# Two of four token tiles go through every expert densely, the other two stay gathered

## The chip, the cores and the metric

One of the cores of a Trainium2 chip runs the whole program. The metric is device time in microseconds (us) of one execution. A core has TensorE (PE; its weight loads are PEld), VectorE (DVE), ScalarE (ACT), GpSimd (POOL), which also issues the gathers, and SyncE (SP), which issues all other transfers. Sixteen DMA engines move data between HBM and the on-chip memory (SBUF); TensorE writes to PSUM, which has eight banks of 128 x 512 f32.

## The reference

Two layers over 512 tokens of width 1024. Each is a block of attention, which the change leaves alone, and a retrieval from 16384 experts, cut here to what it computes:

```python
qry = (hf @ w_q).reshape(t, 8, 2, 128)
sc = einsum('thcd,hcnd->thcn', qry, sub_keys)         # 128 scores for each of 16 lists
s1, i1 = top_k(sc[:, :, 0], 16); s2, i2 = top_k(sc[:, :, 1], 16)
cand = s1[..., :, None] + s2[..., None, :]            # 256 sums for each of 8 heads
best, sel = top_k(cand, 16)
eidx = take(i1 * 128 + i2, sel)                       # 8 x 16 experts of each token
gate = softmax(best)
u = take(u_tab, eidx); a = gelu(einsum('chkd,cd->chk', u, xc))
out = einsum('chk,chkd->cd', gate * a, take(v_tab, eidx))
```

`u_tab` and `v_tab` have 16384 rows of 1024 f32 in each layer, 67.1 MB each. Everything is f32.

## The kernel before

Tokens lie in four tiles of 128, one token per partition. After attention a tile's projected queries are multiplied by the sub-keys (`key_scores`, L636), VectorE finds the two top-16 lists, the best 16 sums and the experts' numbers in 21 steps (`route_steps`, L1242 to L1308), ScalarE takes the exponential and VectorE scales it to gates.

**A row** here is one of the 128 chosen experts of every token of a tile, so there are 512 rows in a layer. For each, GpSimd issues one gather (L454) of 128 x 8 KB: the expert's `u` and `v` side by side, for each token its own. VectorE multiplies `u` with the token's H and sums (the dot, L1418). ScalarE takes gelu (L939), scales it by the gate (L945) and writes a diagonal 128 x 128 matrix of these weights (L951). TensorE multiplies the diagonal with `v` in two pieces of 512 columns, summed in PSUM over a tile's 128 rows (L746). 24 of the first 96 rows are added by VectorE instead (`add_row`, L1349, `on_dve`). A ring of six buffers, eight from the second tile on, takes the gathers; a gather waits until its buffer's last row has been used.

The order is written out by hand, by row: `before_row` (VectorE) and `after_row` (TensorE, ScalarE) put other work between the rows. Tile 0's rows have beside them the rest of the output projection and norms, the queries of the other three tiles (`queries_part`, L665, one quarter behind each of rows 22 to 85), and the 21 steps for tile 1 from row 94 on, one a row. Later tiles have the steps for the next tile, one at every fourth row. A semaphore counts what each engine has done (`dot_done`, `w_done`, `diag_ready`, `row_used`, `row_added`).

An f32 matmul stands in the trace as two MATMUL instructions with a weight load each; an order of instructions, as quoted below, has it once.

## Time and profile before

| | |
|---|---|
| runs, median of 3 | 3477.59 us (3471.19 to 3479.91) |
| the profiled execution | 3473.44 us, its span 3471.6 us |
| TensorE / VectorE / ScalarE / GpSimd busy | 82% / 59% / 35% / 33% |
| DMA | 1145.98 MB, 330 GB/s over the span |
| TensorE's granted clock, mean | 0.969 |

The span splits into about 370 us ahead of the first layer's rows, its rows until 1736 us, the second layer's attention until 2091 us, and its rows until 3453 us. A busy share is an average over these; what a stage costs is read from the engine or transfer that the others wait for in it. Start to start of two instructions on one engine, and not the duration of one, says how fast a stream of them runs, since they overlap.

### The profile page before, as it was taken

What the parts mean: (1) busy time and instruction counts of PE and PEld (TensorE: products, weight loads), DVE (VectorE), ACT (ScalarE), POOL (GpSimd) and SP (SyncE); (2) the same over time, 40 slices, a digit from 0 to 9 for tenths busy, and PEclk for the clock granted to TensorE, in tenths of its full rate; (3) what the DMA queues carried; (4) which work ended last, traced back from release to release, by engine and by line L of the source; (5) the groups of instructions that cost most, each with busy time, mean ns of one, the idle gap of its engine ahead of it and who ended that gap; (6) DMA issues with size and microseconds to landing.
All of it is one profiled execution on the core that took longest, in us unless ns stands there. A gap on an engine that the chain in (4) does not pass through costs nothing.

```text
span 3471.6 us, 27972 instructions
## 1 busy us (share of the span) xinstructions
...
## 2 busy tenths in 40 slices
...
GB/s 171 79 49 31 201 404 419 341 343 421 421 421 421 420 421 421 421 421 421 382 110 79 49 37 256 413 415 310 378 421 421 421 421 419 421 422 421 421 421 314
DMA packets 166280, 1145.98 MB, mean 330 GB/s; under 512 B 21360, under 2 KB 21872, under 8 KB 33520
## 3 DMA queue, kind: packets, MB, share of 16 engines
q0 software_dynamic: 147456, 1073.81, 75.4%
q1 hardware_dynamic: 18672, 70.40, 5.3%
...
HBM read 1142.03 MB, written 2.10 MB: 330 GB/s over the span
## 4 chain that ended last, share of the span: by engine, by line
DMA 46%; PE 31%; DVE 14%; ACT 4%; issue 2%; DVEq 1%; SPq 1%; POOL 1%; ACTq 0%; POOLq 0%
DMA WB<-in_peer_uv_dram,SH 23%; DMA HT<-in_peer_uv_dram,SH 15%; PE BK L746 12%; PE BK L494 5%; DMA QK<-in_peer_uv_dram,SH 5%; DVE WB L1418 3%; PE BK L590 3%; DMA SH<-in_peer_uv_dram,SH 3%; PE BK L569 3%; PE BK L628 2%; PE BK L646 2%; ACT SH L951 1%; DVE HT L1418 1%; PE BK L577 1%; ACT SH L945 1%
## 5 line engine op out<-in xcount | busy, mean ns | idle before, releaser
L746 PE MATMUL BK<-WB,SH 128*128 128x512 f32 x2032 | 1026.8, 637 | 317.0 <-ACT SH L951 316.1
L454 POOL DMA_INDIRECT WB<-in_peer_uv_dram,SH x556 | 599.2, 1078 | 1448.5 <-PE BK L746 773.9
L1418 DVE CUSTOM_DVE_ANT_0 WB<-WB,H 128x1024 f32<-128x1024 f32 x556 | 676.3, 1222 | 453.1 <-DMA WB<-in_peer_uv_dram,SH 453.0
L939 ACT ACTIVATE SH<-SH 128x1 f32<-128x1 f32 x1024 | 207.5, 203 | 1607.5 <-DVE SH L1418 1606.9
L746 PEld LDWEIGHTS BK<-WB,SH 128*128 128x128 f32 x2032 | 370.3, 197 | 941.9 <-ACT SH L951 638.0
L746 PE MATMUL BK<-HT,SH 128*128 128x512 f32 x768 | 376.3, 614 | 83.0 <-ACT SH L951 80.2
L951 ACT ACTIVATE SH<-ID,SH 128x128 f32<-128x128 f32 x976 | 391.7, 401 | 31.9
L1418 DVE CUSTOM_DVE_ANT_0 HT<-HT,H 128x1024 f32<-128x1024 f32 x192 | 235.3, 1226 | 223.6 <-DMA HT<-in_peer_uv_dram,SH 223.6
L746 PE MATMUL BK<-SH 128*128 128x512 f32 x552 | 276.8, 625 | 81.3 <-ACT SH L951 81.3
L945 ACT ACTIVATE SH<-SH 128x1 f32<-128x1 f32 x1024 | 301.5, 294 | 33.9
L746 PE MATMUL BK<-QK,SH 128*128 128x512 f32 x552 | 272.5, 617 | 49.8 <-ACT SH L951 49.5
L454 POOL DMA_INDIRECT HT<-in_peer_uv_dram,SH x192 | 209.2, 1090 | 254.8 <-PE BK L746 242.3
L1418 DVE CUSTOM_DVE_ANT_0 QK<-QK,H 128x1024 f32<-128x1024 f32 x138 | 168.9, 1224 | 153.6 <-DMA QK<-in_peer_uv_dram,SH 153.6
L1418 DVE CUSTOM_DVE_ANT_0 SH<-SH,H 128x1024 f32<-128x1024 f32 x138 | 168.9, 1224 | 150.4 <-DMA SH<-in_peer_uv_dram,SH 150.4
L746 PEld LDWEIGHTS BK<-HT,SH 128*128 128x128 f32 x768 | 132.2, 189 | 324.6 <-ACT SH L951 214.3
L494 PE MATMUL BK<-WB,HT 128*128 128x488 f32 x512 | 214.1, 580 | 12.3 <-DVE SH L974 12.3
L454 POOL DMA_INDIRECT SH<-in_peer_uv_dram,SH x138 | 154.5, 1120 | 158.6 <-PE BK L746 151.3
L454 POOL DMA_INDIRECT QK<-in_peer_uv_dram,SH x138 | 148.4, 1075 | 163.9 <-PE BK L746 144.0
L746 PEld LDWEIGHTS BK<-SH 128*128 128x128 f32 x552 | 97.4, 192 | 245.6 <-ACT SH L951 167.3
L665 PE MATMUL BK<-HT,WB 128*128 128x384 f32 x512 | 179.2, 486 | 0.0
L746 PEld LDWEIGHTS BK<-QK,SH 128*128 128x128 f32 x552 | 98.3, 192 | 208.2 <-ACT SH L951 127.5
L974 DVE COPY SH<-BK 128x512 f32<-128x512 f32 (+3 forms) x92 | 59.3, 647 | 172.0 <-PE BK L494 157.9
...
## 6 DMA issues: line engine op xcount, KB each, us to landing
WB<-in_w_q_dram SPq DMA_DIRECT2D x56, 512.0 KB, 7.7
WB<-in_w_in_dram SPq DMA_DIRECT2D x8, 1952.0 KB, 9.5
WB<-in_peer_uv_dram,SH POOLq DMA_INDIRECT x556, 14.7
...
```

The lines of the kernel that those rows point to most:

```text
L454: nc.gpsimd.indirect_dma_start(out=RING[RING_AT[n]], out_offset=None, in_=table, in_offset=bass.IndirectOffsetOnAxis(ap=IDX[t % 2][:, s:s ...
L494: ins = nc.tensor.matmul(b[:, 0:ZC], HT[:, k, t * P:(t + 1) * P], WZ[c][:, k, :], start=(k == 0), stop=(k == KD - 1))
L569: nc.tensor.matmul(BK[:, t, ks], QT[0:w, i % 2, t * P:(t + 1) * P], keys[:, ks], start=True, stop=True).then_inc(s_full, 1)
L590: ins = nc.tensor.matmul(OUT[:, t, :], PT[:, u % 3, kt * P:(kt + 1) * P], v, start=(kt == key_tiles(u)[0]), stop=(kt == key_tiles(u)[-1]))
L628: ins = nc.tensor.matmul(b, HT[:, k, t * P:(t + 1) * P], WO[:, k, n * 512:(n + 1) * 512], start=(k == 0), stop=(k == KD - 1))
L646: ins = nc.tensor.matmul(b.rearrange("p (a n) -> p a n", a=QB), HT[:, k, 0:P], WQ4[(i + WQ_FROM // 4) % (WQ_SLOTS // 4)][:, :, k, :], star ...
L665: ins = nc.tensor.matmul(b[:, 0:SEQ - P], WQ[WQ_FROM + i % QB][:, k, :], HT[:, k, P:SEQ], start=(k == 0), stop=(k == KD - 1))
L746: ins = nc.tensor.matmul(YV[t % 2][:, b, :], DIAG[:, PE_ROWS[n] % NDIAG, :], RING[RING_AT[n]][:, D + b * 512:D + (b + 1) * 512], start=(s ...
L939: nc.scalar.activation(AGELU[:, s:s + 1], ADOT[:, s:s + 1], ACT.Gelu).then_inc(gelu_done, 1)
L945: nc.scalar.activation(WGT[:, s:s + 1], AGELU[:, s:s + 1], ACT.Copy, scale=GATE[t % 2][:, s:s + 1]).then_inc(w_done, 1)
L951: nc.scalar.activation(DIAG[:, PE_ROWS[n] % NDIAG, :], ID[:], ACT.Copy, scale=WGT[:, s:s + 1]).then_inc(diag_ready, 1)
L1418: v.tensor_tensor_reduce(out=u, in0=u, in1=H[:, t, :], scale=1.0, scalar=0.0, op0=ALU.mult, op1=ALU.add, accum_out=ADOT[:, s:s + 1])\
```

## The change

In each layer tiles 0 and 1 stay gathered (`GT = 2`, 256 rows), with a ring of six buffers. Tiles 2 and 3 (256 tokens) go through all 16384 experts:

- **Gates placed** (`onehots`, `second_keys`, `gates_placed`). An expert's number is i1 * 128 + i2. For each token TensorE multiplies a one-hot matrix of i2 (slots x 128) with a one-hot matrix of i1 that carries the gates (slots x 64), which gives the token's gates over 128 x 64 experts. There are two passes of 64 values of i1, each of 64 jobs of four tokens. VectorE writes the gated matrix of every job; the other matrix is written by GpSimd in two of three jobs and by VectorE in the third. ScalarE copies the result to G, one copy for two jobs. Each matrix has two buffers, so job j waits for job j - 2.
- **Experts, streamed** (`dense_dots`, `dense_sums`, `dense_weights`). After each pass come its 32 pairs of 128-expert chunks. Per chunk: 8 matmuls of 128 x 256 (transposed `u` chunk, moving HT), gelu on ScalarE and the product with G on VectorE per pair, 4 matmuls of 512 columns with the `v` chunk, summed in banks 0 to 3 over all 128 chunks. SP loads both chunks, 512 KB each, into four buffers per table.
- Rows 0 to 73 come ahead, 8 rows during each placing of gates, and 83 in each pass's 32 pairs. From row 82 on VectorE adds all rows.
- The queries of the other tiles are put behind rows 22 to 53, two quarters a row. The steps for tiles 2 and 3 stand at rows 56 to 69, three a row, the first five steps for tile 1 at rows 70 and 71, the rest in two halves of four heads beside the pairs of the first pass.
- The rotary tables are loaded in each layer, since their room is used in between, and the next layer's first `w_in` block is loaded at the last chunk's end.

```diff
-R, R_FIRST = 8, 6
+GT, DT = 2, 2
+ROWS = GT * SLOTS
+R = 6
...
+FIRST_ROWS = 74
+OH_PER_ROW = 8
 def on_dve(n):
-    return 24 <= n < 96 and n % 3 == 0
+    return 24 <= n < 56 and n % 2 == 0 or n >= ON_PE
+def on_pool(j):
+    return j % 3 != 2
...
+                for q in range(PAIRS):
+                    if q + 3 < PAIRS:
+                        full(sp, l, ("aT", q + 1))
+                        ut_chunks(q + 3)
+                    if q + 2 < PAIRS:
+                        for c in (2 * q, 2 * q + 1):
+                            chunk_used(sp, l, c)
+                            v_chunk(c + UNITS_OF)
...
                 if l + 1 < DEPTH:
-                    full(sp, l, ("qry", HC - 1))
+                    chunk_used(sp, l, CHUNKS - 2)
                     sp.dma_start(WB[:, WZ_AT[0]:WZ_AT[0] + KD * ZC], w_in[l + 1, 0]).then_inc(ld_wz[0], 16)
...
+        def onehots_free(eng, l, p, j):
+            if j >= 2:
+                onehots_used(eng, l, p, j - 2)
+            elif p == 0:
+                freed(eng, l, ("selT", DT - 1))
+            else:
+                chunk_used(eng, l, p * PASS_CHUNKS - 1)
+        def second_keys(eng, j):
+            for m in range(OH_TOK):
+                k = OH_TOK * j + m
+                ins = eng.tensor_scalar(OH2[j % 2][:, m // 2, m % 2, :], IOT[:], I2T[:, k:k + 1], None, ALU.is_equal)
...
+                def gates_placed(p, j):
+                    name = ("G", p * PASS_JOBS + j // 2)
+                    b = begin(name) if j % 2 == 0 else BK[:, bank(name), :]
+                    pe.wait_ge(oh_dve, (l * PASSES + p) * PASS_OH + j + 1)
+                    if on_pool(j):
+                        pe.wait_ge(oh_pool, (l * PASSES + p) * POOL_OH[-1] + POOL_OH[j])
+                    for m in range(OH_TOK):
+                        at = (j % 2 * OH_TOK + m) * PASS_CHUNKS
+                        ins = nc.tensor.matmul(b[:, at:at + PASS_CHUNKS], OH2[j % 2][:, m // 2, m % 2, :], OH1[j % 2][:, m, :],
+                                               start=True, stop=True)
+                    ins.then_inc(psum_full if j % 2 else oh_used, 1)
+                def dense_dots(q):
+                    b = begin(("aT", q))
+                    for n in range(2):
+                        c = 2 * q + n
+                        pe.wait_ge(ld_u[c % UNITS_OF], (l * CHUNKS + c) // UNITS_OF * 16 + 16)
+                        for k in range(KD):
+                            ins = nc.tensor.matmul(b[:, n * DTOK:(n + 1) * DTOK], UB[c % UNITS_OF][:, k * P:(k + 1) * P],
+                                                   HT[:, k, SEQ - DTOK:SEQ], start=(k == 0), stop=(k == KD - 1))
+                    ins.then_inc(psum_full, 1)
+                def dense_sums(q):
+                    pe.wait_ge(wt_ready, l * PAIRS + q + 1)
+                    for n in range(2):
+                        c = 2 * q + n
+                        pe.wait_ge(ld_v[c % UNITS_OF], (l * CHUNKS + c) // UNITS_OF * 16 + 16)
+                        for t in range(DT):
+                            for b in range(2):
+                                ins = nc.tensor.matmul(YD[t][:, b, :], WT[q % 3][:, n, t * P:(t + 1) * P],
+                                                       VB[c % UNITS_OF][:, b * 512:(b + 1) * 512],
+                                                       start=(c == 0), stop=(c == CHUNKS - 1))
+                        ins.then_inc(v_used, 1)
...
+                for p in range(PASSES):
+                    for j in range(PASS_OH):
+                        gates_placed(p, j)
+                        n = rows_by(p, j)
+                        if j % OH_PER_ROW == OH_PER_ROW - 1 and not on_dve(n):
+                            add_row(n)
...
+                    dense_dots(first)
+                    for q in range(first, first + PASS_PAIRS):
+                        if q + 1 < first + PASS_PAIRS:
+                            dense_dots(q + 1)
+                        dense_sums(q)
...
+                    for i in range(DT):
+                        if 56 + 7 * i <= s < 63 + 7 * i:
+                            k = 3 * (s - 56 - 7 * i)
+                            run(dense[i][k:k + 3])
...
+                def dense_weights(q):
+                    freed(dve, l, ("aT", q))
+                    j = 2 * q % PASS_CHUNKS
+                    v.tensor_tensor(WT[q % 3], WT[q % 3], G[:, j:j + 2, :], ALU.mult).then_inc(wt_ready, 1)
```

On TensorE from row 22 of a layer on, before (L665 is `queries_part`, L746 a row's two products):

```order
L746 MATMUL BK<-SH 128x512 x2
L665 MATMUL BK<-HT,WB 128x384 x2
L746 MATMUL BK<-QK,SH 128x512 x2
L665 MATMUL BK<-HT,WB 128x384 x4
L746 MATMUL BK<-WB,SH 128x512 x2
L665 MATMUL BK<-HT,WB 128x384 x2
L746 MATMUL BK<-WB,SH 128x512 x2
L665 MATMUL BK<-HT,WB 128x384 x4
```

and now (L784 and L847):

```order
L847 MATMUL BK<-BIG 128x512 x2
L784 MATMUL BK<-HT,WB 128x384 x4
L847 MATMUL BK<-QK,BIG 128x512 x2
L784 MATMUL BK<-HT,WB 128x384 x8
L847 MATMUL BK<-WB,BIG 128x512 x2
L784 MATMUL BK<-HT,WB 128x384 x8
L847 MATMUL BK<-WB,BIG 128x512 x2
L784 MATMUL BK<-HT,WB 128x384 x8
```

Between two rows stand now four matmuls of each of two quarters, where two stood, and every other row has left TensorE.

On VectorE around row 94 of a layer, before (L1418 the dot of a row, L1242 to L1255 steps of tile 1, L1349 a row added):

```order
L1242 MAX SH<-BK 128x8 x16
L1418 ISA SH<-SH,H 128x1024
L1418 ISA SH 128x1
L1246 MAX_INDEX SH<-SH,BK 128x8 x16
L1418 ISA QK,SH<-QK,H 128x1024
L1418 ISA SH 128x1
L1250 MATCH_REPLACE SH<-SH,BK 128x128 x16
L1349 SCALAR_TENSOR_TENSOR X<-WB,SH,X 128x1024
L1418 ISA WB,SH<-WB,H 128x1024
L1418 ISA SH 128x1
L1255 MAX SH<-SH 128x8 x16
```

and now at rows 62 to 64, the end of the steps of tile 2 and the start of those of tile 3 (L1596 is the dot):

```order
L1522 TENSOR_REDUCE BIG<-BIG 128x128
L1529 TENSOR_TENSOR BIG<-BIG 128x128
L1596 ISA WB,BIG<-WB,H 128x1024
L1596 ISA BIG 128x1
L1191 COPY TICK<-LOFF 128x1
L1464 MAX BIG<-BK 128x8 x16
L1468 MAX_INDEX BIG<-BIG,BK 128x8 x16
L1472 MATCH_REPLACE BIG<-BIG,BK 128x128 x16
L1596 ISA WB,BIG<-WB,H 128x1024
L1596 ISA BIG 128x1
L1477 MAX BIG<-BIG 128x8 x16
```

Where one step stood between two dots, there are three.

On TensorE behind tile 0's queries, before, there are rows alone:

```order
L746 MATMUL BK<-WB,SH 128x512 x8
L746 MATMUL BK<-SH 128x512 x2
L746 MATMUL BK<-QK,SH 128x512 x2
L746 MATMUL BK<-WB,SH 128x512 x8
L746 MATMUL BK<-SH 128x512 x2
L746 MATMUL BK<-QK,SH 128x512 x2
```

and now, at the end of the first placing (L814 `gates_placed`, L825 `dense_dots`, L837 `dense_sums`):

```order
L814 MATMUL BK<-HT 128x64 x32
L847 MATMUL BK<-WB,BIG 128x512 x2
L814 MATMUL BK<-HT 128x64 x32
L847 MATMUL BK<-WB,BIG 128x512 x2
L825 MATMUL BK<-HT,WB 128x256 x16
L825 MATMUL BK<-HT,H 128x256 x16
L837 MATMUL BK<-GA,HT 128x512 x4
L837 MATMUL BK<-WB,HT 128x512 x4
L825 MATMUL BK<-HT,WB 128x256 x16
L837 MATMUL BK<-WB,HT 128x512 x4
```

The rows have left TensorE behind the placing, and its stream there is the dense products alone.

## Rows read from the trace of the kernel before

**Rows 1.** The page: the chain that ended last, by engine; DMA queues (packets, MB, share).

```profile
DMA 46%; PE 31%; DVE 14%; ACT 4%; issue 2%; DVEq 1%; SPq 1%; POOL 1%; ACTq 0%; POOLq 0%
...
q0 software_dynamic: 147456, 1073.81, 75.4%
q1 hardware_dynamic: 18672, 70.40, 5.3%
```

**Rows 2.** Windows of layer 0: us, busy PE, PEld, DVE, ACT, POOL, clock, DMA share, GB/s.

```profile
660.00:741.00 81.00, 45.86 (x79) 15.42 (x78) 78.67 (x251) 18.08 (x62) 29.00 (x22) 0.87 0.73 272
1140.00:1700.00 560.00, 444.51 (x900) 157.39 (x899) 319.42 (x609) 203.91 (x675) 233.50 (x226) 0.99 1.01 421
```

**Rows 3.** Timeline of VectorE: dots of rows 0, 22 and 511 of layer 0 (start, us).

```profile
369.99 1.23 DVE L1418 CUSTOM_DVE_ANT_0 WB<-WB,H 128x1024 f32<-128x1024 f32 x1 [5.25 <-DMA WB<-in_peer_uv_dram,SH]
...
459.11 1.21 DVE L1418 CUSTOM_DVE_ANT_0 SH<-SH,H 128x1024 f32<-128x1024 f32 x1
...
1734.52 1.22 DVE L1418 CUSTOM_DVE_ANT_0 WB<-WB,H 128x1024 f32<-128x1024 f32 x1 [1.22 <-DMA WB<-in_peer_uv_dram,SH]
```

**Rows 4.** Timeline of TensorE with query projections beside rows, and a 256-column piece.

```profile
471.79 1.88 PE L746 MATMUL BK<-WB,SH 128*128 128x512 f32 x4
473.51 2.74 PE L665 MATMUL BK<-HT,WB 128*128 128x384 f32 x8
...
157.95 0.60 PE L569 MATMUL BK<-QK 128*128 128x256 f32 x2
158.38 0.38 PE L577 MATMUL BK<-ID,SH 128*128 128x128 f32 x2
```

**Rows 5.** Timeline of VectorE: gates of one 128-token tile chosen beside rows.

```profile
662.40 3.27 DVE L1242 MAX8 SH<-BK 128x8 f32<-128x128 f32 x16
...
689.32 2.29 DVE L1262 TENSOR_TENSOR SH<-SH 128x2048 f32<-128x2048 f32 x1
...
720.01 1.22 DVE L1418 CUSTOM_DVE_ANT_0 QK<-QK,H 128x1024 f32<-128x1024 f32 x1
...
721.33 2.29 DVE L1288 TENSOR_TENSOR SH<-IOT,SH 128x2048 f32<-128x2048 f32 x1
...
740.89 1.22 DVE L1418 CUSTOM_DVE_ANT_0 WB<-WB,H 128x1024 f32<-128x1024 f32 x1
```

**Rows 6.** Timeline of VectorE: a row added on VectorE, and the dot behind it.

```profile
604.29 1.28 DVE L1349 SCALAR_TENSOR_TENSOR X<-WB,SH,X 128x1024 f32<-128x1024 f32 x1
605.49 1.22 DVE L1418 CUSTOM_DVE_ANT_0 WB<-WB,H 128x1024 f32<-128x1024 f32 x1
```

**Rows 7.** Timeline of TensorE: 128 columns and 512 columns at either clock.

```profile
372.61 2.92 PE L636 MATMUL BK<-SH 128*128 128x128 f32 x24 [0.77 <-ACT SH L757]
...
644.56 1.86 PE L636 MATMUL BK<-SH,QRY 128*128 128x128 f32 x8
...
654.07 3.78 PE L746 MATMUL BK<-WB,SH 128*128 128x512 f32 x4 [4.15 <-ACT SH L951]
```

**Rows 8.** Timeline of VectorE: two comparisons by a constant, back to back.

```profile
714.67 0.23 DVE L1281 TENSOR_SCALAR SH<-SH 128x128 uint32<-128x128 uint32 x1
714.82 0.22 DVE L1282 TENSOR_SCALAR SH<-SH 128x128 uint32<-128x128 uint32 x1
```

**Rows 9.** Timeline of GpSimd: a select of 128 columns, a product of 1536.

```profile
1.23 0.28 POOL L423 TENSOR_SCALAR_AFFINE_SELECT ID<-ID 128x128 f32<-128x128 f32 x1 [0.29 <-issue]
...
142.52 3.45 POOL L441 TENSOR_TENSOR SH<-SH,ROPE 128x1536 f32<-128x1536 f32 x1
```

**Rows 10.** The gathers into WB: duration in ns, least, median, most.

```profile
L454 POOL DMA_INDIRECT WB<-in_peer_uv_dram,SH x556: 932/937/3017, 364.2 to 3436.6; - x186
```

**Rows 11.** The page's DMA issues: size of each, us to landing.

```profile
WB<-in_w_q_dram SPq DMA_DIRECT2D x56, 512.0 KB, 7.7
WB<-in_w_in_dram SPq DMA_DIRECT2D x8, 1952.0 KB, 9.5
```

More of the change, by code:

```diff
@@ L82 @@
 RING_USE = [RING_AT[:n + 1].count(RING_AT[n]) for n in range(ROWS)]
+POOL_OH = [sum(on_pool(k) for k in range(j + 1)) for j in range(PASS_OH)]
 HEADS = [(g, h) for g in (0, 2, 1, 3) for h in range(NH)]
@@ new lines, in add_row @@
+                def add_row(n):
+                    pe.wait_ge(diag_ready, l * PE_ROWS[-1] + PE_ROWS[n])
+                    landed(pe, l, n)
+                    for b in range(2):
+                        ins = nc.tensor.matmul(YV[:, b, :], DIAG[:, PE_ROWS[n] % NDIAG, :],
+                                               RING[RING_AT[n]][:, D + b * 512:D + (b + 1) * 512],
+                                               start=(n == 0), stop=(PE_ROWS[n] == PE_ROWS[-1]))
+                    ins.then_inc(row_used, 1)
@@ L1341, in _, with outputs, split @@
-                first, rest = route_steps(0, 0, EARLY), route_steps(0, EARLY, PH)
-                later = [None] + [route_steps(t) for t in range(1, NT)]
+                def outputs(t, ys):
+                    for b in range(2):
+                        xs = X[:, t, b * 512:(b + 1) * 512]
+                        v.tensor_tensor(xs, xs, ys[:, b, :], ALU.add)
+                def split(steps):
+                    return steps[0] + steps[1]
+                gate = [g.rearrange("p (h k) -> p h k", h=PH) for g in GATE]
@@ new lines, in _ @@
+                early = split(route_steps(0, 0, EARLY, REST, SUMS[:, 0:EARLY], [o[:, 0:EARLY] for o in ONE]))
+                late = split(route_steps(0, EARLY, PH, REST, SUMS[:, EARLY:PH], [o[:, EARLY:PH] for o in ONE]))
+                dense = [split(route_steps(GT + i)) for i in range(DT)]
+                half = PH // 2
+                room = ROOM_1.rearrange("p (h n) -> p h n", h=half)
+                room_one = ROOM_1.rearrange("p (h k a) -> p h k a", h=half, k=TOPK)
+                second = route_steps(1, 0, PH, REST_1)[0]
@@ new lines, in _, with run, dot @@
+                halves = [route_steps(1, i * half, (i + 1) * half, REST_1, room, [room_one, room_one])[1]
+                          for i in range(2)]
+                last_steps = halves[0] + halves[1]
+                def run(steps):
+                    for step in steps:
+                        dve.drain()
+                        step()
+                def dot(n):
+                    t, s = n // SLOTS, n % SLOTS
+                    landed(dve, l, n)
+                    u = RING[RING_AT[n]][:, 0:D]
+                    v.tensor_tensor_reduce(out=u, in0=u, in1=H[:, t, :], scale=1.0, scalar=0.0,
+                                           op0=ALU.mult, op1=ALU.add, accum_out=ADOT[:, s:s + 1])\
+                        .then_inc(dot_done, 1)
```

592 lines of the change are left out of this document (360 added, 232 removed).

## The prediction

> **What bounds the kernel now.** I read the chain that ended last, then the windows of a layer, then the timelines inside them. The chain is 46% DMA and 31% TensorE [rows 1]; the windows say where. From 1140 to 1700 us the DMA share is 1.01 at 421 GB/s while TensorE is busy 444.5 of 560 us at clock 0.99 [rows 2]. The gathers move 1073.81 MB [rows 1], 1.0486 MB a row, so a row costs 1.0486 / 0.421 = 2.49 us there, whatever the engines do. From 660 to 741 us it is VectorE: 78.7 busy of 81 us, DMA share 0.73, TensorE's clock 0.87 [rows 2]; one tile's experts are chosen beside the rows. Layer 0's row stage goes from 370.0 to 1734.5 + 1.2 = 1735.7 us [rows 3], 1365.7 us, of which 512 x 2.49 = 1275 are pure DMA.
>
> **What the change does to the DMA.** 256 rows go (268 MB a layer), the two tables come once (134 MB). By bytes that saves 134 / 0.421 = 319 us a layer. This counts only as far as DMA stays the bound, so I cost each stretch by its slowest engine. An f32 matmul is two MATMULs: 4 of 512 columns go in 473.51 - 471.79 = 1.72 us, so 0.43 each; 2 of 256 columns in 158.38 - 157.95 = 0.43, so 0.215 [rows 4]; 24 of 128 columns in 2.92 us, with the last one's 0.28 taken off 2.64 / 23 = 0.115 [rows 7].
>
> **Stretch A, rows 0 to 73.** Rows 0 to 21 are unchanged. From row 22 TensorE does two query quarters a row: 8 MATMULs of 384 columns, about 2.58 us (0.3225 each; the 2.74 of [rows 4] less the overlap at its end), 32 rows: 82.6 us. 17 of these rows are also added on TensorE, 17 x 1.72 = 29.2. Together 111.8 us for 32 rows, 3.5 a row against 2.49 for DMA: TensorE is the bound. Row 22's dot starts at 459.1 [rows 3], its diagonal is ready 2.3 us later, then 111.8, then one wait for the last copy and 32 MATMULs of 128 columns, 1.5 + 3.7. That is 578.3 us. At row 56 VectorE takes over. One tile's 21 steps stood from 662.40 to 740.89, 78.5 us, with 20 dots between; a dot with what follows it is 721.33 - 720.01 = 1.32 us [rows 5], so the steps are 78.5 - 26.4 = 52.1. Rows 56 to 69: two tiles 104, 14 dots 18.5, gates and waits 2, so 124.5. Rows 70 to 73: the first five steps of tile 1, 662.40 to 689.32 less 5 dots, 20.3 [rows 5], 4 dots 5.3, gates 0.9, so 26.5. The last transposed selection reaches SBUF about 6 us later (dot, diagonal, two products at low clock, transposes, three copies; an estimate). A ends at 735 us, 365 us after it began, with 74 rows done where DMA alone needs 184.
>
> **Stretch B, gates placed, twice a layer, 64 jobs each.** DMA has next to nothing to do (12 gathers, the first chunks), and no row of before shows this work. Bounds for one job:
> - TensorE, 8 MATMULs of 64 columns: 8 x 0.115 = 0.92 if a weight load sets the pace as at 128 columns; half of that, 0.46, if columns do; at the lower clock, 1.2 GHz, 128 columns take 1.70 / 8 = 0.21 (1.86 less the end of the last, about 0.16) [rows 7], so 1.7 at most. I take 0.92.
> - VectorE, 4 gated comparisons of 64 columns: 714.82 - 714.67 = 0.15 us for 128 columns by a constant [rows 8]. I take 0.15 (0.10 to 0.2), 0.6 a job, and 0.7 more in every third job.
> - GpSimd, 4 comparisons of 128 columns: between 0.28 (a select) and 3.45 / 12 = 0.29 for 128 of a product's columns plus a start [rows 9]. I take 0.32, 1.28 a job, in two of three jobs; up to 0.5 is open.
>
> With two buffers, job j + 2 starts after TensorE has used j, with about 0.25 us to signal. Laid out: GpSimd 0 to 1.28 and to 2.56, TensorE for the second job until 3.5, signal 3.7, GpSimd again: 3.7 us for three jobs, 1.25 a job. GpSimd also issues gathers at 0.94 us each [rows 10], and its work and VectorE's don't fall in step. I take 1.45, so 93 us, plus 8 rows' dots and products at 2 us: 109. Cheapest: all overlaps perfect, 0.95 a job and 1.7 a row, 75. Dearest, TensorE at 1.7 and GpSimd at 2.0 in series for half of the jobs: 150.
>
> The Trainium skill's page "TensorE: Matmul & The Clock Gate", LDWEIGHTS, puts a load at the number of its columns over 1.2 GHz. By it 64-column products cannot go faster than 107 ns each; that would be 0.85 us a job, and B would stay near 107 us.
>
> **Stretch C, 32 pairs, twice a layer.** TensorE per pair: 32 MATMULs of 256 columns, 6.88, and 16 of 512, 6.88: 13.76 us; 32 pairs 440. The clock was 0.99 in the steady window [rows 2], and back-to-back work should hold it. DMA per pair: 83 / 32 = 2.6 rows x 2.49 = 6.5, and 4 chunks of 0.524 MB. The hardware queue moved 70.4 MB in 5.3% of the span [rows 1], 383 GB/s, so 5.5: 12.0 us, 87% of TensorE's. A chunk load is asked for about 20 us before its use and a load of this size landed after 7.7 [rows 11]. VectorE: 2.6 rows at 1.32 + 605.49 - 604.29 = 2.52 [rows 6], 6.6; product with G 0.6; in the first pass 33 us of tile 1's steps, 2 a pair: 9.2. Its product for a pair comes about 6 us after the dots, TensorE wants it after 13.8. Both lie beside TensorE. If that cover is gone, the price is what they exceed 13.76 by, times 64. With 2 us to start a pass C is 442.
>
> **Around it.** The next layer's first `w_in` block is asked for 3.4 us ahead of the last product; it lands after 9.5 [rows 11], and its first use is about 10 us after. So 0, or 6 if it comes late. The last two tiles take two more VectorE additions, 1.2, and the 3 us between the last dot and its product go: -2 a layer. The rotary reload is hidden by the first projections: 0.
>
> **The sum.** Per layer 365 + 2 x 109 + 2 x 442 = 1467, before 1365.7: +101.5, less 2. Two layers (the second has the same instructions): +199. The profiled execution took 3473.44 us, so 3672; the median of the runs is 4 us higher: **3676 us**.
>
> **The rivals.**
> 1. *Gates are placed cheaply.* B is 75: 3676 - 4 x 34 = 3540. For it: no engine has more than 0.95 us of work a job. Against: four engines hand over twice a job with two buffers.
> 2. *GpSimd and VectorE take turns at SBUF.* Gathers, 0.94 us in the median, took up to 3.0 [rows 10], so something holds GpSimd up. If no comparison of one overlaps one of the other, three jobs cost 2.5 + 2.56 plus TensorE's end, 5.6: B is 119 + 16 = 135, and 3676 + 104 = 3780. The Trainium skill, "SBUF — State Buffer", Who interferes with whom, has this as a rule: a VectorE tensor_scalar in a two-port mode and a GpSimd instruction block each other fully. By it this rival would be the forecast; no row of before has a GpSimd comparison beside one of VectorE.
> 3. *Faster: B at TensorE's column rate.* 64 jobs of 0.46 and 8 rows of 1.72 make 43: 3676 - 4 x 66 = 3412. It decides as soon as B is below 109 - 199 / 4 = 59 us. Against: VectorE's own work in B is 64 x 0.6 + 21 x 0.7 + 8 x 1.32 = 64.
> 4. *C is bound by chunks, not by TensorE.* 4 KB pieces beside gathers stretch DMA to 15 us a pair: + 64 x 1.25 x 2 = 3836.
> 5. *C runs at the DMA's pace, as the bytes say.* A pair would take 12.0 us: 3676 - 64 x 1.76 x 2 = 3451. It needs the 256-column products in 5.1 us instead of 6.88, and [rows 4] speak against it.
>
> **How the numbers follow.** Forecast 0.55, with B 95 to 122, so 3620 to 3728 as its own range; rival 1 0.13, rival 2 0.18, rival 3 0.06, rival 4 0.05, rival 5 0.03. A difference under 0.3% (10 us) can't be told from none. Faster: rivals 3 and 5, less the part near zero, 0.08; within 0.3% 0.03; slower 0.89. The range takes B from 75 to 150, 3540 to 3840.
>
> **What would show it.** C: TensorE over 97% busy at clock 1.00, 13.8 us from one pair to the next, DMA share near 0.87. B: about 110 us each, DMA share below 0.3, TensorE's clock below 1 in parts, VectorE and TensorE waiting for GpSimd. A: 365 us from first dot to first comparison, with VectorE over 95% busy at rows 56 to 73. The forecast is wrong if B lasts under 60 us, if 16 MATMULs of 256 columns take much less or more than 3.4 us in a stream, or if C shows waits for `u` or `v` chunks.

## The result and the profile after

| | before | after |
|---|---|---|
| median of 4 runs each | 3477.86 us | 3956.68 us (3954.37 to 3957.87) |
| ratio | | 1.138, 95% interval 1.136 to 1.140 |
| the profiled execution's span | 3471.6 us | 3954.6 us |
| TensorE's granted clock, mean | 0.969 | 0.875 |

The change makes the kernel 479 us slower. The forecast was slower too, 3676 us, but its range ended at 3840. The page of the kernel after, the lines that answer to [rows 1] (the DMA queues, then the chain by engine and by line):

```profile
q0 software_dynamic: 73728, 536.90, 36.2%
q1 hardware_dynamic: 94512, 339.39, 23.7%
...
PE 74%; POOL 10%; DVE 10%; DMA 1%; DVEq 1%; ACT 1%; issue 1%; SPq 1%; ACTq 0%
PE BK L825 22%; PE BK L837 22%; POOL HT L430 10%; PE BK L814 5%; PE BK L613 5%; PE BK L784 4%; PE BK L847 4%; PE BK L709 3%; PE BK L747 2%; PE BK L688 2%; PE BK L765 1%; PE BK L696 1%; DVEq L1589 1%; DVE BIG L1497 1%; DVE BIG L1468 1%
```

Half of the gathered bytes are gone, and DMA has fallen from 46% of the chain to 1%. In its place stand the dense products (L825, L837) and, a surprise, GpSimd's comparisons (L430). The windows of layer 0 split this by stretch: the end of A, the first placing B, the pairs C, the second placing (us, busy PE, PEld, DVE, ACT, POOL, clock, DMA share, GB/s):

```profile
579.00:735.00 156.00, 68.26 (x149) 29.89 (x147) 145.30 (x582) 23.01 (x66) 18.47 (x18) 0.66 0.39 139
735.00:924.00 189.00, 138.44 (x544) 116.18 (x545) 94.16 (x356) 25.14 (x56) 119.98 (x181) 0.55 0.15 50
924.00:1366.00 442.00, 441.71 (x1537) 291.94 (x1535) 258.61 (x382) 60.62 (x204) 116.72 (x83) 1.00 0.93 343
1366.00:1533.00 167.00, 119.50 (x515) 112.68 (x516) 103.81 (x364) 21.65 (x48) 125.02 (x181) 0.51 0.16 52
```

In C TensorE is never idle, at clock 1.00. In B no engine is: TensorE 73%, GpSimd 63%, VectorE 50%, DMA 15%, the clock about half. The stretches of placing last 189.5, 166.3, 189.0 and 166.8 us (first gated comparison, L1622, to the first dense dots), 712 together; the prediction had 4 x 109 = 436. The difference, 276, is nearly that of the times, 3957 - 3676 = 281. So all but 5 us of the miss lies in B.

What one job looks like there, in the timeline of layer 0's second placing (start, us):

```profile
1439.63 3.65 PE L814 MATMUL BK<-HT 128*128 128x64 f32 x16 [0.44 <-POOL HT L430]
...
1441.61 1.11 DVE L1622 TENSOR_SCALAR HT<-IOT,HT,GC 128x64 f32<-128x64 f32 x4 [0.61 <-PE BK L814]
1441.67 6.87 POOL L430 TENSOR_SCALAR HT<-IOT,HT 128x128 f32<-128x128 f32 x8 [2.18 <-PE BK L814]
...
1444.25 1.94 PE L814 MATMUL BK<-HT 128*128 128x64 f32 x8 [0.97 <-POOL HT L430]
1444.28 1.21 DVE L1596 CUSTOM_DVE_ANT_0 WB<-WB,H 128x1024 f32<-128x1024 f32 x1
...
1446.80 1.01 DVE L430 TENSOR_SCALAR HT<-IOT,HT 128x128 f32<-128x128 f32 x4
```

TensorE's 16 MATMULs of 64 columns take 3.65 us, less the last one's end 0.215 each, so 1.7 us a job, the upper end of the prediction's bounds. GpSimd has waited 2.18 us for TensorE, TensorE then waits for GpSimd. The groups say the same for all four stretches:

```profile
L814 PE MATMUL BK<-HT 128*128 128x64 f32 x2048 | 458.7, 412 | 173.7 <-POOL HT L430 168.7
...
L430 POOL TENSOR_SCALAR HT<-IOT,HT 128x128 f32<-128x128 f32 x688 | 454.3, 676 | 220.3 <-PE BK L814 205.4
```

One comparison of GpSimd costs over 0.6 us, where 0.32 was taken. With 2.45 us of GpSimd, 1.7 of TensorE, about 0.25 a signal and two buffers, three jobs take 7.0 us. In the trace they do: where no row falls between, three jobs are 6.99 us from start to start. That makes 149 us for 64 jobs. The rest goes with the eight rows: 5.1 us each in a layer's first placing, where TensorE adds them, mostly at the low clock, and 2.2 each in the second, where VectorE does.

### The profile page after: what moved, and what is told of

It reads as the page before. It is cut to its first block, busy times and chain, and to the rows that moved or that the text cites. A ratio compares the mean times of both kernels' runs of the same rounds, so it can differ in the third digit from the quotient of the medians.

```text
span 3954.6 us, 36694 instructions
## 1 busy us (share of the span) xinstructions
PE 3469.3 (88%) x12548; PEld 2297.7 (58%) x12548; DVE 2236.7 (57%) x5312; ACT 753.4 (19%) x2110; POOL 1174.2 (30%) x1223
## 4 chain that ended last, share of the span: by engine, by line
PE 74%; POOL 10%; DVE 10%; DMA 1%; DVEq 1%; ACT 1%; issue 1%; SPq 1%; ACTq 0%
PE BK L825 22%; PE BK L837 22%; POOL HT L430 10%; PE BK L814 5%; PE BK L613 5%; PE BK L784 4%; PE BK L847 4%; PE BK L709 3%; PE BK L747 2%; PE BK L688 2%; PE BK L765 1%; PE BK L696 1%; DVEq L1589 1%; DVE BIG L1497 1%; DVE BIG L1468 1%
## 5 line engine op out<-in xcount | busy, mean ns | idle before, releaser
L560 POOL DMA_INDIRECT WB<-in_peer_uv_dram,BIG x344 | 447.4, 1301 | 1608.0 <-DVE X L1605 803.5
L814 PE MATMUL BK<-HT 128*128 128x64 f32 x2048 | 458.7, 412 | 173.7 <-POOL HT L430 168.7
L814 PEld LDWEIGHTS BK<-HT 128*128 128x128 f32 x2048 | 436.6, 320 | 212.9 <-issue 155.6
L1605 DVE SCALAR_TENSOR_TENSOR X<-WB,BIG,X 128x1024 f32<-128x1024 f32 x254 | 326.2, 1284 | 352.6 <-ACT BIG L1099 334.6
L430 POOL TENSOR_SCALAR HT<-IOT,HT 128x128 f32<-128x128 f32 x688 | 454.3, 676 | 220.3 <-PE BK L814 205.4
L837 PE MATMUL BK<-WB,HT 128*128 128x512 f32 x1024 | 459.7, 592 | 0.0
L825 PE MATMUL BK<-HT,WB 128*128 128x256 f32 x2048 | 457.1, 382 | 0.0
L1596 DVE CUSTOM_DVE_ANT_0 WB<-WB,H 128x1024 f32<-128x1024 f32 x344 | 418.7, 1218 | 62.7 <-DMA WB<-in_peer_uv_dram,BIG 62.5
L825 PE MATMUL BK<-HT,H 128*128 128x256 f32 x2048 | 452.5, 379 | 0.0
L825 PEld LDWEIGHTS BK<-HT,WB 128*128 128x128 f32 x2048 | 392.7, 192 | 81.6 <-issue 30.8
L825 PEld LDWEIGHTS BK<-HT,H 128*128 128x128 f32 x2048 | 389.1, 190 | 78.5 <-issue 28.7
L1622 DVE TENSOR_SCALAR HT<-IOT,HT,GC 128x64 f32<-128x64 f32 x1024 | 268.8, 328 | 172.7 <-PE BK L814 154.0
L847 PE MATMUL BK<-WB,BIG 128*128 128x512 f32 x360 | 224.9, 762 | 125.2 <-ACT BIG L1105 124.6
L837 PEld LDWEIGHTS BK<-WB,HT 128*128 128x128 f32 x1024 | 194.6, 190 | 219.3 <-issue 216.2
L837 PE MATMUL BK<-GA,HT 128*128 128x512 f32 x512 | 230.2, 592 | 0.0
L837 PE MATMUL BK<-GG,HT 128*128 128x512 f32 x512 | 230.2, 592 | 0.0
L847 PEld LDWEIGHTS BK<-WB,BIG 128*128 128x128 f32 x360 | 80.0, 236 | 235.9 <-ACT BIG L1105 160.1
```

The costliest lines, as they stand in the source:

```text
L430: ins = eng.tensor_scalar(OH2[j % 2][:, m // 2, m % 2, :], IOT[:], I2T[:, k:k + 1], None, ALU.is_equal)
L560: nc.gpsimd.indirect_dma_start(out=RING[RING_AT[n]], out_offset=None, in_=table, in_offset=bass.IndirectOffsetOnAxis(ap=IDX[t][:, s:s + 1] ...
L814: ins = nc.tensor.matmul(b[:, at:at + PASS_CHUNKS], OH2[j % 2][:, m // 2, m % 2, :], OH1[j % 2][:, m, :], start=True, stop=True)
L825: ins = nc.tensor.matmul(b[:, n * DTOK:(n + 1) * DTOK], UB[c % UNITS_OF][:, k * P:(k + 1) * P], HT[:, k, SEQ - DTOK:SEQ], start=(k == 0), ...
L837: ins = nc.tensor.matmul(YD[t][:, b, :], WT[q % 3][:, n, t * P:(t + 1) * P], VB[c % UNITS_OF][:, b * 512:(b + 1) * 512], start=(c == 0), s ...
L847: ins = nc.tensor.matmul(YV[:, b, :], DIAG[:, PE_ROWS[n] % NDIAG, :], RING[RING_AT[n]][:, D + b * 512:D + (b + 1) * 512], start=(n == 0), ...
```

## The experiments

The theory: GpSimd's own cost and TensorE's low clock, chained by two buffers. The rivals: GpSimd and VectorE lock each other out of SBUF; the clock alone.

**1. Four smaller buffers.** `OH_TOK = 2`, four buffers, four jobs to a PSUM bank:

```diff
-OH_TOK = 4
+OH_TOK, OHB, PER = 2, 4, 4
...
-            if j >= 2:
-                onehots_used(eng, l, p, j - 2)
+            if j >= OHB:
+                onehots_used(eng, l, p, j - OHB)
```

> The one-hots of two tokens make a job instead of those of four, in four buffers instead of two, in the same memory; all instructions are the same, only the hand-overs are other. Hand-over theory (GpSimd's comparisons cost 0.6 us themselves, and with two buffers GpSimd and TensorE take turns): with four buffers the costliest single engine sets the pace, TensorE's 1.7 us for four tokens at 1.2 GHz, so a placing stretch is 64 x 1.7 + 8 rows x 3.8 = 140 us instead of 179, and the time 3957 - 4 x 39 = 3800 us (3740 to 3840). SBUF theory (GpSimd and VectorE lock each other out, a comparison of GpSimd is 0.32 us alone): the two still take turns whatever the buffers, 2.45 us of GpSimd and about 1.1 us of VectorE a job, so the stretch stays over 165 us and the time over 3900 us. Clock theory (all is TensorE's lower clock): between them, about 3850 us.

Measured: 3806 us; of this and of every experiment up to number 7 there is one run. The stretches came to 151 and 129 us, twice. Windows of this run inside the two placings of layer 0:

```profile
735.00:885.00 150.00, 127.73 (x543) 108.21 (x544) 97.69 (x356) 25.41 (x58) 121.09 (x181) 0.59 0.17 58
1329.00:1453.00 124.00, 109.50 (x500) 106.86 (x501) 109.57 (x359) 20.86 (x45) 120.46 (x177) 0.51 0.19 66
```

The same instructions cost 151 us less in other hand-overs, to which the full lock gives no answer: GpSimd's mean duration was 664 ns against 676. The chain of two buffers is real. With four, the costliest engine sets the pace in the second placing: GpSimd is 120 of 124 us busy, where the expectation had named TensorE.

**2. No comparisons on GpSimd.**

```diff
 def on_pool(j):
-    return j % 3 != 2
+    return False
```

> VectorE makes all comparisons, GpSimd only issues gathers. Hand-over theory: VectorE needs 1.33 + 0.97 = 2.3 us for a job of four tokens, TensorE 1.7 us beside it; 64 x 2.3 + 8 rows x 1.5 = 160 us a stretch instead of 179, the time 3957 - 4 x 19 = 3880 us (3840 to 3920). SBUF theory: without GpSimd's comparisons VectorE's fall from 0.25 us (64 columns) and 0.33 us (128) to 0.15 us, 1.2 us a job; then TensorE's 1.7 us sets the pace, a stretch is 140 us and the time 3800 us. VectorE's durations in the trace tell the two apart: 298 ns for 64 columns as before, or near 150 ns.

Measured: 3850 us. Two engines do better than three. VectorE's durations were to decide between the theories. The gated comparison's median is 310 ns in the kernel after and 308 here, nowhere near the 150 of the SBUF theory. The means fell a little, from 328 to 311 ns, and for 128 columns from 316 to 282. The groups of the latter, first the kernel after, then this run, and a job of this run:

```profile
L430 DVE TENSOR_SCALAR HT<-IOT,HT 128x128 f32<-128x128 f32 x336 | 79.7, 316 | 138.6 <-PE BK L814 138.6
```

```profile
L430 DVE TENSOR_SCALAR HT<-IOT,HT 128x128 f32<-128x128 f32 x1024 | 223.3, 282 | 113.3 <-PE BK L814 92.7 <-ACT GC L1075 13.8 <-PE BK L837 6.5
...
790.11 0.87 DVE L430 TENSOR_SCALAR HT<-IOT,HT 128x128 f32<-128x128 f32 x4
790.89 0.98 DVE L1622 TENSOR_SCALAR HT<-IOT,HT,GC 128x64 f32<-128x64 f32 x4
```

So VectorE's job is 1.8 us, not the 2.3 expected, since its instructions overlap, and something of the lock exists.

**3. TensorE kept busy.** Two unread products of 256 columns behind every job:

```diff
+FILL = 2
...
                     ins.then_inc(psum_full if j % 2 else oh_used, 1)
+                    for k in range(FILL):
+                        nc.tensor.matmul(BK[:, 1 if p == 0 else 6, 0:256], ID[:], HT[:, k, SEQ - DTOK:SEQ], start=True, stop=True)
```

> After every job of four tokens TensorE also does two f32 products of 256 columns that nobody reads (4 MATMULs, 0.86 us at 2.4 GHz, 1.7 us at 1.2 GHz), in a PSUM bank that is free there. Clock theory: TensorE stays busy enough to be given 2.4 GHz, a job's products take 0.9 us instead of 1.7, three jobs 2 x 2.45 + 0.9 + signals = 6.15 us instead of 7.0, so a stretch is 147 us instead of 179 and the time 3957 - 4 x 32 = 3830 us (3790 to 3870), with the granted clock near 1.0 in the stretch. If the clock isn't the cause (comparisons alone set the pace): no gain, 3957 to 4000 us. If the extra work doesn't raise the clock, it costs: 1.7 us more a job of TensorE, 3.4 in all, a stretch of 220 us or more, the time over 4100 us.

Measured: 3860 us, at the end of the clock theory's range. Windows of this run, the two placings of layer 0:

```profile
734.00:889.00 155.00, 138.07 (x800) 111.31 (x801) 96.26 (x355) 25.16 (x56) 117.81 (x181) 0.98 0.16 54
1330.00:1488.00 158.00, 137.61 (x766) 117.86 (x766) 106.31 (x364) 20.97 (x45) 123.83 (x181) 0.88 0.16 56
```

The clock is 0.98 and 0.88. The job's own products take 0.9 us instead of 1.7, and although 0.9 us of unread ones came on top, the stretches fell from 189.5 and 166.3 to 155.9 and 159.2 us. The low clock is a cause, not a mark of idleness alone.

**4. The operations by themselves.** A kernel of its own with streams on GpSimd, VectorE and TensorE.

> A kernel of its own, which computes nothing of the reference: 24 comparisons of 128 columns on GpSimd with nothing beside them, then 8 each of 64, 256 and 512 columns; then on VectorE alone 24 of 128 columns and 24 gated ones of 64; then both engines at once; and TensorE: 8 products of 64 columns after a pause, 16 of 512 to raise the clock, 32 of 64, 4 of 512, 32 of 128, 4 of 512, 200 of 64. Own-cost theory: GpSimd's comparison takes 0.6 us alone and the same beside VectorE, VectorE's 64-column one 0.25 us from one to the next alone and beside. SBUF theory: GpSimd's takes about 0.32 us alone and 0.6 us or more beside VectorE; VectorE's 0.15 us alone. TensorE: 64-column f32 products (two MATMULs each) 0.23 us apart at 2.4 GHz and 0.43 us at 1.2 GHz if a weight load sets the pace at either clock; half of that if columns do.

Timeline, start and length in us; on GpSimd L51 is alone, L63 beside VectorE's L83 and L85:

```profile
5.60 13.88 POOL L51 TENSOR_SCALAR POOLED<-KEYS,TH 128x128 f32<-128x128 f32 x24 [5.17 <-DMA TH<-in_x_dram]
19.66 0.44 POOL L57 TENSOR_SCALAR WIDE<-KEYS,TH 128x64 f32<-128x64 f32 x1 [0.18 <-issue]
...
24.49 0.92 POOL L57 TENSOR_SCALAR WIDE<-KEYS,TH 128x256 f32<-128x256 f32 x1 [0.16 <-issue]
...
33.17 1.56 POOL L57 TENSOR_SCALAR WIDE<-KEYS,TH 128x512 f32<-128x512 f32 x1 [0.16 <-issue]
...
57.56 14.54 POOL L63 TENSOR_SCALAR POOLED<-KEYS,TH 128x128 f32<-128x128 f32 x24 [10.75 <-DVE GATED L78]
```

```profile
46.92 4.79 DVE L73 TENSOR_SCALAR COMPARED<-KEYS,TH 128x128 f32<-128x128 f32 x24 [46.92 <-POOL WIDE L57]
51.63 5.44 DVE L75 TENSOR_SCALAR GATED<-KEYS,TH 128x64 f32<-128x64 f32 x24
...
62.53 6.87 DVE L85 TENSOR_SCALAR GATED<-KEYS,TH 128x64 f32<-128x64 f32 x24
```

```profile
19.62 3.65 PE L97 MATMUL ps<-X,KEYS 128*128 128x64 f32 x16 [19.62 <-POOL POOLED L51]
23.06 16.40 PE L100 MATMUL ps<-X,KEYS 128*128 128x512 f32 x32
39.30 7.25 PE L102 MATMUL ps<-X,KEYS 128*128 128x64 f32 x64
...
49.88 7.31 PE L106 MATMUL ps<-X,KEYS 128*128 128x128 f32 x64
```

GpSimd's comparison costs 13.88 / 24 = 0.578 us alone and 0.606 beside VectorE's short ones: the own-cost theory holds. From 64 to 512 columns it goes from 0.44 to 1.56: 2.5 ns a column and 0.28 us a start. VectorE's cost 0.20 us (128 columns) and 0.227 (64, gated), 0.286 beside GpSimd. TensorE's MATMULs of 64 columns go 0.11 us apart behind the long ones (L102) and 0.21 ahead of them (L97), after a pause. This trace has no record of the clock before 28.0 us, but the long ones of L100 go 0.85 us apart until then and 0.43 behind it, so L97 ran at 1.2 GHz and L102 at 2.4: the pace of short MATMULs follows the clock.

**5. The terms put back one by one.** Half of GpSimd's comparisons, which leaves the other half of those jobs' gates placed wrongly; one-hots in bf16, which halves the MATMULs and rounds the gates; both, where TensorE reads each of GpSimd's matrices twice:

```diff
-            for m in range(OH_TOK):
+            for m in range(OH_TOK // 2 if on_pool(j) else OH_TOK):
```

```diff
-        OH2 = [HT[:, 2 + 3 * b:4 + 3 * b, 0:DTOK].rearrange("p a (t n) -> p a t n", n=P) for b in range(2)]
+        OH2 = [HT[:, 2 + 3 * b:4 + 3 * b, 0:P].bitcast(BF16).rearrange("p a (t n) -> p a t n", n=P) for b in range(2)]
```

> GpSimd makes two of its four comparisons in a job (the other two tokens' one-hots stay what they were, so their gates are placed wrongly); that is 1.2 us, near the 1.28 us that the prediction took for all four. All else as in the changed kernel. Own-cost theory with TensorE at 1.2 GHz: TensorE's 1.7 us a job is now the bound, a stretch is 64 x 1.75 + 15 to 30 = 127 to 142 us, the four together 540 instead of 715, the time 3780 us (3740 to 3820). SBUF theory: VectorE's 128-column comparisons in every third job fall towards 0.87 us for four, and the time may fall below 3740.

Measured: 3799 us, 158 less than the kernel after.

> The one-hots and gates are written as bf16 (gates are rounded to bf16 by it), so a product of 64 columns is one MATMUL instead of two: TensorE's job is 4 MATMULs, at most 0.85 us at 1.2 GHz and 0.46 at 2.4, instead of 1.7. GpSimd's and VectorE's instructions are the same in number and size. Hand-over theory: three jobs take 2 x 2.45 + 0.85 + signals = 6.1 us instead of 7.0, 2.0 a job, a stretch 131 + 12 to 25 = 150 us instead of 179, the time 3840 us (3800 to 3880). If a bf16 write made a comparison much cheaper on GpSimd, below 0.5 us, the time would be below 3780.

Measured: 3812 us, 145 less.

> Two buffers and jobs of four tokens as in the changed kernel, one-hots and gates in bf16 (TensorE's job 4 MATMULs, 0.85 us even at 1.2 GHz), and GpSimd makes two of four comparisons, of which TensorE uses each twice (gates are placed wrongly). So both engines cost per job what the prediction took, 0.92 and 1.28 us, without unread products. If GpSimd's and TensorE's terms are the whole miss, the stretches come to 64 x 1.45 + 16 = 109 us where the rows are added on VectorE and 93 + 8 x 3.8 = 123 where TensorE adds them at 1.2 GHz: four together 464 instead of 715, the time 3706 us (3670 to 3745). If VectorE's term (taken as 0.6 us a job, measured 1.0) matters as much, the time is over 3750.

Measured: 3665 us, 291 less, nearly the sum of the two. Windows of this run, first and second placing of layer 0:

```profile
732.00:843.00 111.00, 47.50 (x287) 23.80 (x288) 91.55 (x356) 25.62 (x56) 69.91 (x95) 0.62 0.24 82
...
1285.00:1389.00 104.00, 29.15 (x268) 19.13 (x269) 100.30 (x363) 22.40 (x48) 72.55 (x95) 0.51 0.27 91
```

With GpSimd at 1.4 and TensorE below 0.85 us a job the stretches last 112 and 99 us where the prediction had 109, and the time is 11 us from the forecast's 3676. So GpSimd's and TensorE's terms account for the miss of 281 us within 11. This run's own expectation, 3706 us (3670 to 3745), missed by 40: it had the placings at 123 and 109 us. In the second VectorE has become the bound, with 100 of the window's 104 us busy. The clock stayed low here too (0.62, 0.51); that it cost little, since the job was short at either clock, is argued, as no run has these jobs at the full clock.

**6. Two that misjudged the clock.** One unread product instead of two (0.43 us at 2.4 GHz), in every job with half of GpSimd's comparisons, or in every second job of two tokens:

> GpSimd again makes two of four comparisons (1.2 us a job), and TensorE does one unread f32 product of 256 columns after each job, 0.43 us, to be given 2.4 GHz. This puts back what the prediction assumed: GpSimd 1.28, TensorE 0.92 a job. If these two terms are the whole miss, a placing stretch comes to 64 x 1.45 + 8 rows of 2 us = 109 us, with the unread products up to 125: four together 436 to 500 instead of 715, the time 3680 to 3740 us. If something else in the stretch was missed as well (rows, evictions, VectorE), it stays over 3760.

> Jobs of two tokens in four buffers, as before, and after every second job one unread f32 product of 256 columns on TensorE (0.43 us at 2.4 GHz). If hand-overs and TensorE's clock are two causes that act through each other: with TensorE at 0.92 + 0.43 us for four tokens and the buffers decoupled, GpSimd's own work is the bound, 2/3 x 2.45 = 1.63 us for four tokens, 64 x 1.63 = 104 us, and 16 to 25 for the eight rows; four such stretches 480 to 510 us where there were 715, so about 3735 us (3700 to 3770). If the small jobs had already taken all that the clock could give (one cause alone), no gain over them: 3800 us or, by the unread products, 3830.

Measured: 3812 and 3866 us, both misses. Windows of the first, both placings of layer 0:

```profile
733.00:861.00 128.00, 116.31 (x670) 94.99 (x671) 93.50 (x356) 25.15 (x56) 69.17 (x95) 0.89 0.19 62
1303.00:1461.00 158.00, 153.87 (x639) 142.56 (x640) 103.00 (x364) 21.01 (x46) 68.92 (x95) 0.55 0.17 56
```

Where the clock was 0.89 the stretch took 129 us, near the 125 expected at most, against 150 in the run with half of the comparisons alone. In the second the clock stayed at 0.55 with TensorE 97% busy, and it took 159 us against 130: there the unread products were a pure loss. The streams differ in the eight rows, which TensorE adds in the first placing only. Why one was granted mostly the higher level and the other mostly the lower was not settled.

**7. Another way of placing.** bf16, four buffers, a job's comparisons of one kind as one instruction on VectorE, GpSimd's share every second job:

```diff
+            if not on_pool(j):
+                return eng.tensor_tensor(OH2[j % OHB], IOT[:].unsqueeze(1).broadcast_to([P, OH_TOK, P]),
+                                         I2T[:, k:k + OH_TOK].unsqueeze(2).broadcast_to([P, OH_TOK, P]), ALU.is_equal)
```

> The same result by another way of placing: bf16 one-hots in four buffers; VectorE compares all four tokens of a job in one instruction (tensor_tensor over 4 x 64 and, in every second job, over 4 x 128, with the gate multiplied in by a second instruction), GpSimd makes the 128-column one-hots of every second job. GpSimd 2.45 us in two jobs, 1.2 each; VectorE 0.35 + 0.35 + a drain + half of 0.6 = 1.1 us each, and 8 rows at 1.3 to 2.6; TensorE 0.85. With four buffers the costliest engine sets the pace: a stretch is 64 x 1.2 + 10 to 20 = 92 us (85 to 105), the time 3957 - 715 + 4 x 92 = 3610 us (3580 to 3665). If with the buffers decoupled the engines still wait on each other, over 3700.

Measured: 3728 us, a miss of 118. GpSimd was the bound, and its comparison had become dearer:

```profile
L435 POOL TENSOR_SCALAR HT<-IOT,HT 128x128 bf16<-128x128 f32 x512 | 436.8, 867 | 15.6 <-PE BK L842 7.8 <-ACT GC L1080 6.7
```

867 ns each with 15.6 us of waiting in the whole run. That asked for a look at what stood beside it.

> A kernel of its own, which computes nothing of the reference. Seven times 24 GpSimd comparisons of 128 columns (0.578 us each alone), beside them on VectorE: nothing; tensor_tensor comparisons with broadcast operands into bf16, 512 wide; tensor_tensor additions of 1024; scalar_tensor_tensor of 1024; copies of 1024; comparisons of 1024 by a constant per row; tensor_tensor of 512 into bf16. Own-cost theory: 24 take 13.9 us in every stage. Sharing theory: beside instructions of VectorE with two tensor operands GpSimd is slowed to what it showed in the run with wide comparisons, 0.87 us each, 21 us for 24, and beside one-operand instructions less, 14.5 us. Lock theory (they take turns fully): beside any VectorE instruction the 24 take as much longer as VectorE is busy, over 27 us.

Timeline, 24 comparisons of GpSimd (L54) alone, then beside VectorE's tensor_tensor comparisons, tensor_tensor additions, scalar_tensor_tensor and copies:

```profile
8.33 13.95 POOL L54 TENSOR_SCALAR POOLED<-KEYS,TH 128x128 f32<-128x128 f32 x24 [7.91 <-DVE GATED L64]
...
22.61 21.23 DVE L68 TENSOR_TENSOR SQUARE<-KEYS,TH 128x512 bf16<-128x512 f32 x32
22.79 26.07 POOL L54 TENSOR_SCALAR POOLED<-KEYS,TH 128x128 f32<-128x128 f32 x24 [0.51 <-DVE GATED L64]
...
49.20 14.31 DVE L74 TENSOR_TENSOR WIDER<-X,OTHER 128x1024 f32<-128x1024 f32 x12
49.38 28.53 POOL L54 TENSOR_SCALAR POOLED<-KEYS,TH 128x128 f32<-128x128 f32 x24 [0.51 <-DVE GATED L64]
63.99 4.82 DVE L74 TENSOR_TENSOR WIDER<-X,OTHER 128x1024 f32<-128x1024 f32 x4 [0.48 <-issue]
...
78.23 20.88 DVE L79 SCALAR_TENSOR_TENSOR WIDER<-X,TH,OTHER 128x1024 f32<-128x1024 f32 x16
78.42 26.38 POOL L54 TENSOR_SCALAR POOLED<-KEYS,TH 128x128 f32<-128x128 f32 x24 [0.52 <-DVE GATED L64]
...
105.13 16.42 DVE L84 COPY WIDER<-X 128x1024 f32<-128x1024 f32 x24
105.31 25.08 POOL L54 TENSOR_SCALAR POOLED<-KEYS,TH 128x128 f32<-128x128 f32 x24 [0.51 <-DVE GATED L64]
```

Beside long instructions of VectorE the 24 take 25 to 31 us instead of 14; the two stages not shown took 24.9 us beside comparisons of 1024 columns and 31.3 beside additions of 512 columns into bf16. None of the three theories gave this: the sharing theory had 21 us beside two operands and 14.5 beside one, and the lock theory 14 plus all of VectorE's busy time, 30.4 us beside the copies and 33.1 beside the additions of 1024 columns, where 25.1 and 28.5 were measured.

What one comparison costs beside VectorE can be estimated from what was left when VectorE had ended. Beside the copies GpSimd still ran 8.8 us, 15 comparisons' worth at 0.578, so only 9 were made in 16.2 us, 1.8 us each. The same working gives 1.4 us beside the tensor_tensor comparisons (0.66 us each on VectorE), 2.3 beside the additions (1.2), 1.5 beside scalar_tensor_tensor (1.3) and 1.6 beside VectorE's comparisons of 1024 columns (0.74). Beside the same comparison of 128 columns (0.2 us) it was 0.606. So the length of VectorE's instruction matters, but it isn't all: the copies, half as long as the scalar_tensor_tensor, held GpSimd up more. What sets the price among the long ones stays open.

The Trainium skill, "SBUF — State Buffer", Who interferes with whom, has GpSimd and VectorE exclude each other when VectorE copies in a two-port mode, and meet at the reads when it has two inputs. These stages agree in the direction. A lock that VectorE holds from one instruction to the next does not show: beside its additions GpSimd finished about 8 comparisons while VectorE's ran 14.31 / 12 = 1.19 us apart.

**8. Two versions that are faster than both.** As 7, and the `v` half of the dense stage in bf16: the chunks are cast by the DMA that loads them, issued by GpSimd, and the weights written as bf16. Dots stay f32.

```diff
-        WT = [HT[:, 2 + 2 * b:4 + 2 * b, 0:DTOK] for b in range(3)]
+        WT = [HT[:, 2 + 2 * b:4 + 2 * b, 0:P].bitcast(BF16) for b in range(3)]
...
-                    sp.dma_start(VB[c % UNITS_OF], peer_uv[l, c * P:(c + 1) * P, D:2 * D])\
+                    nc.gpsimd.dma_start(VB[c % UNITS_OF], peer_uv[l, c * P:(c + 1) * P, D:2 * D])\
```

> As the run before, and the second half of the dense stage in bf16: the v chunks are cast to bf16 by the DMA that loads them (on GpSimd's queue), the weights are written as bf16, so a pair's sums are 8 MATMULs of 512 columns at one pass, 1.7 us instead of 6.88; the dots stay f32, 6.88. TensorE needs 8.6 us a pair, DMA 12.0, VectorE 9.2. If the dense stretch was bound by TensorE alone, it now goes at the DMA's 12.0 to 12.4 us a pair: 384 to 400 us instead of 441, four of them 164 to 228 us less, the time 3610 - 195 = 3415 us (3360 to 3480), against 3478 of the kernel before. If f32 products weren't the bound, or if GpSimd's queue can't issue gathers and chunks in time, it stays near 3610 us.

Measured: 3434.39 us, ratio to before 0.988 (0.987 to 0.990). That it fell into its range is luck in part: the expectation started 118 us too low, from the one for experiment 7, and took 195 us for the gain, where it was 294.

> As the version with v in bf16 (3434 us), but VectorE makes all one-hots, none on GpSimd. There a placing stretch took 121 us with GpSimd hardly ever idle at 0.87 us a comparison. VectorE's own work for a job is 0.35 + 0.6 + 0.37 us and a drain, about 1.35 us, 86 us for 64 jobs, and 10 to 21 for eight rows: 97 to 107 us, so 14 to 24 less four times, the time 3434 - 70 = 3365 us (3335 to 3400). If GpSimd hadn't been the bound there, VectorE's extra 32 instructions would add 20 us a stretch: 3500 us.

Measured: 3386.70 us, ratio 0.974 (0.973 to 0.976). Windows of the last version: placing, pairs, placing of layer 0:

```profile
734.00:839.00 105.00, 48.01 (x288) 24.25 (x289) 96.31 (x208) 25.91 (x56) 8.65 (x8) 0.59 0.31 102
840.00:1208.00 368.00, 303.26 (x1280) 224.66 (x1279) 262.30 (x380) 62.57 (x204) 130.37 (x146) 0.92 1.00 360
1209.00:1318.00 109.00, 24.13 (x252) 15.06 (x252) 103.64 (x212) 21.62 (x45) 8.07 (x8) 0.50 0.32 111
```

The pairs take 368 us instead of 442, in both versions, with DMA at 1.00 where TensorE was: 11.5 us a pair, 4 x 74 = 296 us less where 3728 - 3434 = 294 were measured. That shows in reverse that f32 products bound C. The placing is now VectorE's, 96 and 104 us busy. It is another precision than the kernel before, so this is a way on, not a like for like gain.

## Why the prediction missed

- **Direction and place.** Right: DMA stopped being the bound, C became TensorE's, B came on top with DMA at 0.15. The size was wrong by 281 us.
- **Stretch A, 365 us ending at 735.** Right: the first gated comparison came at 734.9. VectorE was 145.3 of 156 us busy from 579 on, 93%, and 97% without the 6.4 us of waiting for the last selection, where over 95% and about 6 us were named.
- **Stretch C, 442 us, 13.8 a pair.** Right: 924.4 to 1365.7 is 441 us. The products of one pair and the dots of the next, TensorE, in place of [rows 4]:

```profile
1541.03 7.07 PE L825 MATMUL BK<-HT,H 128*128 128x256 f32 x32
1547.94 3.60 PE L837 MATMUL BK<-GA,HT 128*128 128x512 f32 x8
1551.37 3.60 PE L837 MATMUL BK<-WB,HT 128*128 128x512 f32 x8
1554.81 7.07 PE L825 MATMUL BK<-HT,WB 128*128 128x256 f32 x32
```

  1554.81 - 1541.03 = 13.78. Only the DMA share, 0.93, is above the 0.87 named. Rivals 4 and 5 are out.
- **Stretch B, GpSimd at 0.32 a comparison: failed.** It is 0.578 alone. The bound came from [rows 9], a select of 0.28 us, which is no more than the start that experiment 4 found, and a product divided by twelve, which has next to no start in it. Either alone was half the cost; their sum, 0.28 + 128 x 3.45 / 1536, would have been 0.57. The prediction wrote "plus a start" and then added 0.03 us for it. Undone, this term gave 158 us.
- **Stretch B, TensorE at 0.92 a job: failed.** The clock in B was 0.55 and 0.51. The working had the price at 1.2 GHz, 1.7, as its upper end and [rows 7] showed such a stretch behind a pause, yet it took the full clock for a stretch that it had itself described as waiting. Undone by half as many MATMULs, 145 us. In experiment 4 short MATMULs went 0.11 us apart at 2.4 GHz and 0.21 at 1.2. The Trainium skill, "TensorE: Matmul & The Clock Gate", LDWEIGHTS, has 107 ns for 128 columns, which agrees with the first and not with the second; the measurement decides.
- **VectorE at 0.15 a comparison of 64 columns: too low,** about 0.22 from start to start in B, but it cost nothing as long as two others were slower: experiment 5 came to 3665 with it.
- **A row at 2 us in B: too low,** 5.1 in the first placing and 2.2 in the second, 51 us over the four stretches. It doesn't show in the sum by luck: the 1.45 us a job stood 0.2 above what the layout gave, which is 51 us as well, and the chain needed no such surplus.
- **The chain of three jobs.** The layout was right. Filled with 2.45 and 1.7 it gives what was measured; with the wrong prices it gave 1.25 a job, taken as 1.45. The dearest case, 150 us, put TensorE at 1.7 beside GpSimd at 2.0, so even the bound rested on 0.5 us a comparison.
- **Rival 2, turns at SBUF, 3780.** Its mechanism exists beside long instructions, but is small here: GpSimd's 172 comparisons are busy 110.8 us in the first placing and 115.9 in the second, 0.64 and 0.67 us each. That is 11 and 17 us a stretch over 0.578, where the own cost is 44 over 0.32. The rival's own price, 135 us a stretch, was short of the 178 measured too, since it kept 0.32 us a comparison and the full clock. Rivals 1 and 3 were out with the prices.
